# Hybrid encoder trunk with PEER experts: gate copies moved ahead of the gelu, 1 KB gate stores, one-operation one-hots, 20 dot products moved behind the last gate job

### What is the reference?

```python
q = (h @ w_query).reshape(B, L, PEER_HEADS, 2, PEER_HALF)            # 8 heads
s = jnp.einsum('blhtd,htnd->blhtn', q, sub_keys)                     # 128 keys, twice
s1, i1 = lax.top_k(s[:, :, :, 0], 16)
s2, i2 = lax.top_k(s[:, :, :, 1], 16)
cand_s = s1[..., :, None] + s2[..., None, :]
cand_i = i1[..., :, None] * 128 + i2[..., None, :]
top_s, pos = lax.top_k(cand_s, 16)
idx  = take_along_axis(cand_i, pos); gate = softmax(top_s)           # 128 experts a token
a   = gelu(einsum('tkd,td->tk', u_tab[idx], h))
out = einsum('tk,tkd->td', gate * a, v_tab[idx])                     # of 16384 experts
```

### What does the change do?

1. ACT's copies of a step's two gate jobs stand ahead of that step's gelu.
2. The gates lie in DRAM in groups of four keys, so that a piece of a store has rows of 1 KB. SP issues the stores, at fixed places among the u loads (`store_after`). Stage 2 loads the gates of four chunks at once (768 KB) into two buffers, the second of them in the place of u.
3. `second` is made by four instructions of 128 elements, is_equal and mult in one, with the scalars from `col`; two instructions of 128x512 become these four. A copy of the iota in PSUM is their source, and one copy of the transposed indices and gates from PSUM to `col` is added for each tile.
4. 16 dot products in each route, 20 in the jobs of each tile, and 20 behind the last gate job. The gelu of the dot products and its waits move behind step 127, and DVE's wait for it from before the first `gate` to the first `add_value`.

```diff
-        v_loaded, act_loaded, g_loaded = k.sems[41:45], k.sems[45:49], k.sems[49:53]
+        v_loaded, act_loaded, g_loaded = k.sems[41:45], k.sems[45:49], k.sems[49:51]
...
+        g_store = [stages[:, 0, half_v + RING * DENSE:half_v + (RING + GROUP) * DENSE],
+                   ring[0][:, :, :, :].rearrange("p r k n -> p (r k n)")[:, 0:GROUP * DENSE]]
+        iota_all = k.bank[3][:, 3 * P:4 * P]
...
-        ROUTE_DOTS = {0: 0, 1: 18, 2: 18, 3: 18}
-        JOB_DOTS = {1: 24, 2: 24, 3: 26}
+        ROUTE_DOTS = {0: 0, 1: 16, 2: 16, 3: 16}
+        JOB_DOTS = {1: 20, 2: 20, 3: 20}
+        LAST_DOTS = KK - sum(ROUTE_DOTS.values()) - sum(JOB_DOTS.values())
...
-            return times
+            return times + [at + x / 3 for x in range(LAST_DOTS)]
...
-            return 18 if j < R_SLOTS else math.ceil(times[j - R_SLOTS] + 1) + 2
+            return 18 if j < R_SLOTS else min(NKEY - 1, math.ceil(times[j - R_SLOTS] + 1) + 2)
+        def store_after(t, half, piece):
+            if half == 0:
+                return START[t] + 13 + piece
+            return START[t] + 21 + (2 * piece if t < TT - 1 else piece // 2)
```

```diff
 SP
+                def load_gates(turn, g):
+                    at = turn * (BODY // GROUP) + g
+                    e.dma_start(g_store[g % 2], gates[bass.ds(at, 1)].rearrange("o p n -> p (o n)")).then_inc(g_loaded[g % 2], 16)
+                def store_gates(t, half, piece):
+                    each = NKEY // GROUP // PIECES
+                    e.wait_ge(staged, job(t, 0) + (half + 1) * JOBS // 2)
+                    e.dma_start(gate_rows[piece * each:(piece + 1) * each, :, 2 * (t - 1) + half, :].rearrange("g p x -> p g x"),
+                                stages[:, half, ...]).then_inc(stored[half] if piece else stored_first[half], 16)
...
+                    if n % GROUP == 0 and regroup:
+                        e.wait_ge(gated, at - GROUP)
+                        load_gates(turn, n // GROUP)
...
+                                if n == store_after(t, half, piece):
+                                    store_gates(t, half, piece)
...
+                e.wait_ge(u_split, NKEY - 2)
+                load_gates(0, 1)
```

```diff
 ACT
-                    if n == NKEY - 2:
-                        e.wait_ge(dotted, KK)
-                        e.activation(weights[:, :], dots[:, :], ACT.Gelu_apprx_tanh).then_inc(raised, 1)
+                    for t in range(1, TT):
+                        for q in range(JOBS):
+                            if START[t] + STEPS * q // KT == n:
+                                evict(t, q)
                     gelu(n)
...
-                            if START[t] + (STEPS * (q + 1) - 1) // KT == n:
-                                evict(t, q)
-                                if q >= JOBS // 2 and q % 2 == 1:
-                                    store_gates(t, 0, (q - JOBS // 2) // 2)
-                        piece = n - START[t] - JOBS * STEPS // KT
-                        if 0 <= piece < PIECES:
-                            store_gates(t, 1, piece)
-                    if n >= NKEY - 2:
-                        round_value(0, n - NKEY + 2)
+                e.wait_ge(dotted, KK)
+                for n in range(2):
+                    round_value(0, n)
+                e.activation(weights[:, :], dots[:, :], ACT.Gelu_apprx_tanh).then_inc(raised, 1)
```

```diff
 DVE
+                    e.tensor_copy(col[:, :, :], k.bank[2][:, P:3 * P].rearrange("p (a t) -> p a t", a=2)).then_inc(step, tl.one())
+                    settle()
...
-                        e.tensor_tensor(second[:, s, :, :], keys, bcast(selT[1][:, some], 2, NKEY), ALU.is_equal).then_inc(second_ready, 1)
+                        for a in range(SET):
+                            at = SET * q + a
+                            e.tensor_scalar(second[:, s, a, :], iota_all, col[:, 0, at:at + 1], col[:, 1, at:at + 1],
+                                            ALU.is_equal, ALU.mult).then_inc(oh_ready, 1)
                         e.tensor_tensor(first[:, s, :, :], keys, bcast(selT[0][:, some], 2, NKEY), ALU.is_equal).then_inc(oh_ready, 1)
-                        e.wait_ge(second_ready, n + 1)
-                        e.tensor_tensor(second[:, s, :, :], second[:, s, :, :], bcast(selT[2][:, some], 2, NKEY), ALU.mult).then_inc(oh_ready, 1)
...
+                dot(LAST_DOTS)
...
-                e.wait_ge(raised, 1)
-                e.tensor_tensor(weights[:, :], weights[:, :], own_gate[:, :], ALU.mult).then_inc(weighed, 1)
 scratch
-            ("gates", (NKEY, NKEY, SEQ - P))
+            ("gates", (NKEY // 4, P, 4 * (SEQ - P)))
```

More of the change, by code:

```diff
@@ L1583, in peer_experts @@
     RING = 4
+    GROUP = 4
     BODY = 8
     TURNS = NKEY // BODY
-    step, exped, vec, sel_ready, idx_ready, ramp_ready, held, turned, second_ready, oh_ready, g_done, staged, u_round, u_split, \
-        a_done, gelu_done = k.sems[:16]
+    step, exped, vec, sel_ready, idx_ready, ramp_ready, held, turned, oh_ready, g_done, staged, u_round, u_split, \
+        a_done, gelu_done = k.sems[:15]
     s_loaded, u_loaded, stored, stored_first, a_stored = k.sems[16:18], k.sems[18:21], k.sems[21:23], k.sems[23:25], k.sems[25:29]
     dotted, raised, weighed, added, chunk_done, bank_done, v_round, v_split, gated, act_round, act_split, base_loaded = k.sems[29:41]
-    v_loaded, act_loaded, g_loaded = k.sems[41:45], k.sems[45:49], k.sems[49:53]
+    v_loaded, act_loaded, g_loaded = k.sems[41:45], k.sems[45:49], k.sems[49:51]
     row_got, value_got = k.sems[53:59], k.sems[59:67]
@@ L1613, in peer_experts @@
         v = stages[:, 0, 0:half_v].rearrange("p (r d) -> p r d", r=RING)
-        a_in, g_in = (stages[:, 0, half_v + n * RING * SEQ:half_v + (n + 1) * RING * SEQ].rearrange("p (r t) -> p r t", r=RING)[:, :, 0:DENSE]
-                      for n in range(2))
+        a_in = stages[:, 0, half_v:half_v + RING * DENSE].rearrange("p (r t) -> p r t", r=RING)
+        g_store = [stages[:, 0, half_v + RING * DENSE:half_v + (RING + GROUP) * DENSE],
+                   ring[0][:, :, :, :].rearrange("p r k n -> p (r k n)")[:, 0:GROUP * DENSE]]
+        g_in = [store.rearrange("p (s c t) -> p s c t", s=2 * (TT - 1), c=GROUP) for store in g_store]
+        gate_rows = gates.rearrange("g p (s x) -> g p s x", s=2 * (TT - 1))
         with ExitStack() as until_values:
@@ L1698, in load_value, with load_act, chunk @@
                      .then_inc(v_loaded[n % RING], 16)
-                def load_gated(turn, n):
+                def load_act(turn, n):
                     s, at = n % RING, turn * BODY + n
                     e.dma_start(a_in[:, s, :], acts[bass.ds(at, 1)].rearrange("o p n -> p (o n)")).then_inc(act_loaded[s], 16)
-                    e.dma_start(g_in[:, s, :], gates[bass.ds(at, 1)].rearrange("o p n -> p (o n)")).then_inc(g_loaded[s], 16)
-                def chunk(turn, n):
+                def load_gates(turn, g):
[5 more added lines that the diff above has]
+                    e.dma_start(gate_rows[piece * each:(piece + 1) * each, :, 2 * (t - 1) + half, :].rearrange("g p x -> p g x"),
+                                stages[:, half, piece * NKEY // PIECES * HALF:(piece + 1) * NKEY // PIECES * HALF]
+                                .rearrange("p (g x) -> p g x", g=each)).then_inc(stored[half] if piece else stored_first[half], 16)
+                def chunk(turn, n, regroup):
                     at = turn * BODY + n
@@ L1723, in _ @@
                     load_u(n)
+                    for t in range(1, TT):
+                        for half in range(2):
+                            for piece in range(PIECES):
+                                if n == store_after(t, half, piece):
+                                    store_gates(t, half, piece)
+                for piece in range(PIECES):
+                    if store_after(TT - 1, 1, piece) >= NKEY:
+                        store_gates(TT - 1, 1, piece)
                 e.wait_ge(stored[0], 16 * (PIECES - 1) * (TT - 1))
@@ L1735, in _ @@
                 for n in range(RING, BODY):
-                    chunk(0, n)
+                    chunk(0, n, False)
                 with e.Fori(0, TURNS - 1) as turn:
                     for n in range(BODY):
-                        chunk(turn, BODY + n)
+                        chunk(turn, BODY + n, True)
             @block.scalar
@@ L1762, in gelu @@
                         store_act(n - 1)
-                def store_gates(t, half, piece):
-                    some = slice(piece * NKEY // PIECES, (piece + 1) * NKEY // PIECES)
-                    at = (t - 1) * P + half * HALF
-                    e.wait_ge(staged, job(t, 0) + (half + 1) * JOBS // 2)
-                    e.dma_start(gates[some, :, at:at + HALF].rearrange("c p t -> p c t"),
-                                stage[half][:, some, :]).then_inc(stored[half] if piece else stored_first[half], 16)
                 def evict(t, q):
```

20 lines of the change are left out of this document (12 added, 8 removed).

### What does the profiler show before the change?

How to read it: one execution, slowest core, us unless ns; L and a number is a source line. 1 busy time by engine, 2 the same in 40 slices (tenths; PEclk the granted TensorE clock), 3 DMA queues, 4 the chain that set the end, 5 groups by cost and what they waited for, 6 DMA issues and landing times. The chain is left out here.

```text
span 4063.1 us, 52955 instructions
## 1 busy us (share of the span) xinstructions
PE 3636.7 (90%) x17778; PEld 3158.1 (78%) x17778; DVE 2637.9 (65%) x5262; ACT 1403.6 (35%) x2400; POOL 1658.2 (41%) x1144
## 2 busy tenths in 40 slices
PE   7888999978879779999988899999788887899999
PEld 6467778978879778888873778789788787788887
DVE  7755512867768638888787544148676675388887
ACT  4254433322323223333332543333223232233332
POOL 4623334644646332222156143447455464322221
PEclk8999999988989889999999899999899898999999
DMA  4004225757769589999731132358487686899996
GB/s 138 25 24 136 68 81 174 255 176 235 270 198 310 180 257 389 353 354 354 258 108 33 42 112 65 85 182 276 164 253 247 202 288 196 282 375 354 354 352 245
DMA packets 513025, 858.49 MB, mean 211 GB/s; under 512 B 236577, under 2 KB 340385, under 8 KB 509345
## 3 DMA queue, kind: packets, MB, share of 16 engines
q1 hardware_dynamic: 204064, 486.56, 36.7%
q0 software_dynamic: 73728, 268.47, 17.2%
q10 hardware_dynamic: 235008, 100.69, 9.0%
HBM read 743.37 MB, written 112.20 MB: 211 GB/s over the span
## 5 line engine op out<-in xcount | busy, mean ns | idle before, releaser
L1844 POOL TENSOR_TENSOR t_ul<-t_u,t_uh 128x1024 fp32r<-128x1024 f32 x168 | 405.5, 2414 | 453.7 <-ACT t_uh L1748 453.1
L1857 POOL DMA_INDIRECT t_stages<-in_peer_v,t_idx x256 | 261.3, 1021 | 749.5 <-DVE pair L2048 702.1
L2076 PE MATMUL pair<-h_high,t_uh 128*128 128x384 f32 x1376 | 508.7, 370 | 44.2 <-ACT t_act L1758 24.2
L1758 ACT ACTIVATE t_act<-pair 128x384 f32<-128x384 f32 x256 | 125.8, 491 | 1133.5 <-PE pair L2076 1049.8
L2111 PE MATMUL pair<-t_v_early,t_ah 128*128 128x512 f32 x1536 | 478.2, 393 | 26.8 <-DVE t_v_early L2037 26.8
L2076 PE MATMUL pair<-h_low,t_uh 128*128 128x384 f32 x1376 | 492.8, 358 | 0.0
L2076 PE MATMUL pair<-h_high,t_ul 128*128 128x384 f32 x1376 | 491.3, 357 | 0.0
L2111 PE MATMUL pair<-h_high,t_ah 128*128 128x512 f32 x1536 | 472.8, 389 | 0.0
L2088 PE MATMUL pair<-t_second,t_first 128*128 128x128 f32 x1536 | 232.8, 299 | 181.1 <-ACT t_stages L1780 181.1
L2009 DVE TENSOR_TENSOR t_second<-iota,pair 128x512 f32<-128x512 f32 x192 | 131.9, 687 | 374.0 <-PE pair L2088 337.3
L2088 PEld LDWEIGHTS pair<-t_second,t_first 128*128 128x128 f32 x1536 | 211.4, 207 | 209.9 <-ACT t_stages L1780 209.9
(11 more groups left out here) (425 smaller groups left out, 8216.2 us busy)
## 6 DMA issues: line engine op xcount, KB each, us to landing
t_u<-in_peer_u SPq DMA_DIRECT2D x256, 512.0 KB, 4.3
t_stages<-in_peer_v SPq DMA_DIRECT2D x256, 512.0 KB, 5.3
acts<-t_act ACTq DMA_DIRECT2D x256, 192.0 KB, 4.3
gates<-t_stages ACTq DMA_DIRECT2D x96, 512.0 KB, 7.4
t_stages<-acts SPq DMA_DIRECT2D x256, 192.0 KB, 5.3
t_stages<-gates SPq DMA_DIRECT2D x256, 192.0 KB, 5.6
p_w_raw<-in_peer_wq SPq DMA_DIRECT2D x64, 256.0 KB, 3.0
m_w_raw<-in_w_in SPq DMA_DIRECT2D x48, 256.0 KB, 2.7
```

The source lines that it names most:

```text
L1758: e.activation(act[:, n % A_SLOTS, :], k.bank[n % 2][:, 0:DENSE], ACT.Gelu_apprx_tanh).then_inc(gelu_done, 1)
L1844: e.tensor_tensor(ul[n % U_SLOTS], u[:, n % U_SLOTS, :, :], uh[n % U_SLOTS].bitcast(F32), ALU.subtract).then_inc(u_split, 1)
L1857: e.indirect_dma_start(value_slot[j % V_SLOTS], None, v_rows, bass.IndirectOffsetOnAxis(ap=idx[:, j:j + 1], axis=0)).then_inc(value_got[j ...
L2076: mm = e.matmul(out, a[n % U_SLOTS][:, q, :], b[:, 1:TT, q, :], start=(q == 0 and m == 0), stop=(q == KT - 1 and m == 2))
```

### How fast was the old version?

| what | us |
|---|---|
| median of 3 runs (35.92 to 45.26 above 4000) | 4043.3 |
| the profiled execution, its own time | 4064.89 |
| its span, first to last instruction | 4063.1 |
| PE busy (matmul) | 3636.7, 90% |
| DVE busy | 2637.9, 65% |
| ACT busy | 1403.6, 35% |
| POOL busy | 1658.2, 41% |

### What was expected?

PE's waits for ACT's gate copies, and the lowered clock behind them, were taken as the bound. 317 + 26 + 5 + 0 = 348 us less: 3717 profiled, 3696 against the median; range 3660 to 3800.

### Did it help?

New time over old: 0.9211, so faster.

The changed kernel takes **3721.8 us** (median of 4 runs, 3717.03 to 3727.24) against 4040.5 for the kernel before in the same comparison (4 runs, 4035.92 to 4045.26): a ratio of **0.9211, 95% interval [0.9194, 0.9229]**, 319 us less. Forecast were 3696 us and a range of 3660 to 3800. The profiled execution took 3717.0 us, its span is 3715.2 and its mean granted clock 0.969.

The account below looks back on a forecast made before the run.

Parts of the forecast that it names:

- The gate term: Gate steps: copies ahead of the gelu end PE's wait, a step takes 5.95 us, clock stays up; gain 317 us.
- The rival that it stays low: Gate steps: short gate matmuls keep the clock low even without the wait; 178 us stay, 3874 us; 7%.
- the small operations at 0.60: Gate steps: small DVE operations cost 0.60 us each, a step takes 7.5 us; 197 us gained in all, 3847 us; 6%.
- another holder of the bank: Gate steps: copies come early but PE's wait stays, something else holding the bank; 4012 us; 2%.
- SP's queue: u loads wait for the whole store ahead of them on this queue, 18.3 us; slower, 4315 us; 2%.
- The one-hots: DVE in gate steps: four small operations of 0.20 us each, 2.2 us a job, 4.3 a step, under 5.95.
- Behind the gate jobs: Steps after a tile's gate jobs: stores on SP's queue save 38 us, less 12 of new waits; gain 26 us.
- DVE's new waits of 3 us at four places: Free-step stretches up to the transposes: DVE becomes the limit with 2 to 3 us slack; 12 us lost.
- The DMA rival: DMA is the ceiling at 321 GB/s: free steps 4.4 us, change of stages 12 us more a layer; 3727 us; 19%.
- the gain in stage 2: Stage 2: 3 us lost in it instead of 11, since gathers of values no longer wait for the stores.
- Two dots fewer in the first route: First route, where PE waits for DVE: two dots fewer in each of two layers; gain 5 us.
- The change of stages: Stage 2 starts 17 us behind PE's end instead of 8.6, offset within stage 2: 0, bounds -10 and +15 a layer.

Follow-up runs that it names:

- The undone and the single edit: Changed kernel with ACT's copies behind the gelu again: 4042.2 us, ratio 0.9982; kernel before with only the copies moved ahead of the gelu: 3735.1 us, ratio 0.9226.

### Why was the prediction right?

**The gate term, 317 us: exact.** Six stretches of 95.2 us, as 96 x 5.95 = 571 said. It was right that the wait's price is more than the wait: 181 us of waiting (190 said), and 136 of clock. The clock came back at once, 1.00 in the stretch shown. The rival that it stays low (7%) is out: the short gate matmuls alone do not bring it down. The swinging clock that the Trainium skill tells of (TensorE: Matmul & The Clock Gate, A second HAM failure mode: psum-queue depth-cycling) needed the stops: it is in the kernel before, and in the run with late copies, and gone without them. Out too are the rivals of the small operations at 0.60 (6%), of another holder of the bank (2%) and of SP's queue (2%): u loads land in 4.9 us. The undone and the single edit show by themselves that this term is ACT's order alone.

**The one-hots: a term with the wrong size that changed nothing.** 0.32 us each instead of 0.20. A job costs 1.88 us with them, one of before 1.80. DVE had room without this part: two jobs of 1.80 with 0.75 dots of 1.21 each are 5.4 us a step, under 5.95. The prediction had these numbers and did not draw from them that the part was without use. The runs with the old one-hots show it.

**Behind the gate jobs, 38 - 12 = 26 us: 35 came.** The gain was near in size (38 said for the four stretches and two tails, 35 in the four stretches), but 6 of the 35 came with the copies' place alone, and 29 with the stores. DVE's new waits of 3 us at four places did not come, by a hair: the gates are ready at 999.58 and the transposes start at 999.64, DVE being busy 74.61 of 74.80 us. The slack of 2 to 3 us was worked out fairly, and 1.7 of it went into the last operation of the route, which took 2.01 us beside a split instead of 0.32; a wait for rows that would have eaten it was an addition by feeling. The reason given for the gain was half right: need and rate did fit (356 GB/s at share 1.00, 342 forecast as the need), but the 256-byte rows fit as well. It was the stores' place on ACT's queue, ahead of the activation stores, or their closer spacing, that had stood in the way. The DMA rival (19%, 3727) fails here: 18 steps take 75, not 79. Its 12 us more lost a layer at the change of stages did come (24 in both layers, the gain in stage 2 taken off), though not by its rate, for 403 GB/s moved and not 321.

**Two dots fewer in the first route, 5 us: 6 came, not through this.** The stretch became shorter by 3 us a layer, but PE's wait at its end grew from 5.2 to 7.6. With 18 dots again it takes 144.0 and 147.4 us in the two layers, with 16 it takes 144.9 and 144.5. That makes some 1 us a layer for two dots, less than the 3.4 us by which the two layers of one run differ; the rest comes with the changed kernel's other parts, and which of them was not tried.

**The change of stages, 0 us: 36 lost, 13 won back. This is the step that failed.** It put the start of stage 2 17 us behind PE's end, by way of the last dot, a split some 2 us late, and 8 us a layer less lost in stage 2. The last dot ended 12.0 us behind PE's end, as it said. Two other terms were too small. PE's end came late itself: the split of step 127 was 5.7 and 5.0 us late, held by the load of u. And the start came 9.8 us behind the last dot and not 4.6, 21.8 behind PE's end, since the activation load landed only 5.5 us behind that dot; the forecast had no wait for a load on this path. The rows had the cause: the prediction counted 20.7 MB for 39 us of steps, 19 us too much, and the stretch lost 19.0 and 17.5 us. But its sum went by the last dot, and not by the 19. The 25.2 MB that moved are 4.5 more than it counted, close to the eight gathers of values, 4.2 MB, which POOL now issues in this stretch. Taking the late dots away gives 19.8 us back in the first layer, taking 3.3 MB of stores away 7.6.

The gain in stage 2 came, 4.5 and 8.3 us where 8 each were said: it takes 525.3 and 524.5 us without a stop, against 529.8 and 532.8. It is no payment for the late start, for without late dots it takes 524.9 and 524.0 after a start 9 to 10 us behind PE's end. In the kernel with the copies alone moved it takes 530.0 and 529.7, so it comes with the other parts of the change, most likely the stores and the loads of gates; no run has one of these alone.

**Against the median.** The sum was 348 us for the profiled execution, where 347.9 came, and by medians 319. The agreement of the first is luck in large part: 24 us too much for the change of stages and stage 2 stand against 9 too little behind the gate jobs and 13 in untouched parts. The 22 us by which the profiled execution lay above the median then known should have been held against the gain: taken off in full, they make the forecast 3718.

### What carries over to other kernels?

Where an engine serves two customers in one step, put first what the bottleneck needs next, and read the price of its wait in steps, not in the wait's own length: here a wait of 2.0 us made the step of the rows 3.9 us longer (3.5 on the mean of the 90 waits), and one moved loop was worth 7.7%. Before work is spread to "where there is room", count bytes in that place, not operations: the stretch with a DMA share of 1 grew and shrank here by about its bytes over the rate. And when a change of four parts is fast, undo the parts one by one; here one of four was worth nothing, and another cost 0.7%.

### What was not expected of the hardware?

**A DVE operation beside a POOL split.** The last operation of the route, 128x128 with all operands in SBUF, takes 0.32 us at 1061.88, just before a split of POOL ends at 1062.05. Where the split has just begun, it ends 0.16 us behind the split's end:

```profile
820.14 2.36 POOL L1868 TENSOR_TENSOR h_low<-t_u,h_high 128x1024 fp32r<-128x1024 f32 x1
```

```profile
820.36 2.30 DVE L2021 TENSOR_TENSOR t_sel<-t_ex,t_esum 128x128 f32<-128x128 f32 x1
```

The same was in the kernel before (829.80 + 2.33 beside 829.63 + 2.35). Operations with an operand in PSUM, the dots and the one-hots, keep their 1.2 and 0.6 us beside a split. The Trainium skill (SBUF — State Buffer, SBUF: two separate sides) has this as a lock on a port pair that the two engines share: who begins first holds it for the whole instruction, and an operation of DVE with both inputs in SBUF asks for it while GpSimd reads. The rows agree on the stop and on the operations that it spares. On who goes first one row does not: in the run with old dots and old one-hots an operation of DVE recorded from 2636.06, before the split at 2636.24, took 2.66 us instead of 0.22 and ended behind it. The forecast had not looked there. A part of the wait at the first transposes is this operation, 2.0 us longer than the 0.32. It is read from the rows of several traces; no run was made for it alone.

**The clock.** With a gap of 2.0 us in a step of 9.8, the granted clock was 0.58 in the 4 us behind it, and 0.86 over the stretch. Without gaps it is 1.00 over the stretch.

**The rate.** The change of stages moved 403 GB/s, stores to DRAM and loads mixed, where stage 2 moves 344 to 358, loads alone. The forecast's 358 was read from loads. The 358 GB/s that the Trainium skill lists (HBM Reference, Specifications (TRN2)) is by the same section a core's share when both cores of a pair stream, with 425 for a core alone. Only one core runs here, and the 403 GB/s agree with that. So the forecast used the wrong one of two figures as a limit; that stage 2 stays at 344 to 358 shows its need, since PE is busy in all of it, and not a limit.
